# Final RMSNorm and the last two column chunks of an output projection, taken tile by tile

## The chip, the cores and the metric

The kernel runs on the 8 NeuronCores of one Trainium2 chip, each with its own share of the data; the cores don't speak with each other. The time is that of the device, in microseconds, of the slowest core. Each core has TensorE (PE), VectorE (DVE), ScalarE (ACT), GpSimd (POOL) and SyncE (SP). POOL's queue issues the weight loads, which convert f32 to bf16 on the way; SP's queue issues the other transfers.

## What is computed

One layer of a hybrid decoder: RMSNorm, a wide input projection, a Mamba-2 scan next to a gated short convolution, an output projection with a residual, and a final RMSNorm. What matters here is the end:

```
out = concat([y_ssd, y_sc], axis=-1) @ w_out      # (rows, 4096) @ (4096, 2048)
u = u + out                                       # residual, f32
y = u * rsqrt(mean(u * u, axis=-1) + 1e-5) * final_norm_w
```

A row of y can be normed only when all 2048 of its columns are there. A core has 1024 rows of prompt and 16 rows of samples, and all of w_out.

## The kernel before

An instruction stream is written down once, in program order. A small scheduler, `Sched`, works out from the keys that each operation reads and writes which operation must wait for which, and puts semaphore waits ahead of it. Every engine works off its own operations in the order of the program, and so do the issuing queues of POOL and SP: what stands behind a waiting transfer on the same queue waits too. `S.dma` is line 82, whoever calls it.

The output projection runs at the end, in two halves (`hp` 0 and 1). A half has four tiles of 128 rows, and the first half also a fifth one of 16 rows, the samples. Each tile has a row block in `out_acc` ([128, 5, 2048] f32, part of `s_big`), into which SP loads the residual rows (`xs`, `xsm`) first. The loads of the second half (line 1086) reuse the blocks of the first, so each waits for the store of the tile that was there; through the keys of `oacc_alias` each also waits for the load before it.

w_out is taken in 8 column chunks (`dc`) of 256 columns. A chunk, 4096 x 256, is 4 MB in HBM and 2 MB in bf16; it goes to one of two slots of `Wout` (the tile `s_Wp`), by a load on POOL's queue (line 1092). A load may begin when the matmuls of the chunk that had the slot are through. The first two chunks are issued ahead (`wo_pre`). For each chunk, all tiles of the half are taken in turn: a group of 32 matmuls (line 1097, 16 from `s_post` and 16 from `s_gi`, or 32 from `s_ysn` for the samples) sums into one of six PSUM banks, and VectorE adds the bank to the tile's block (line 1100). The work on the samples that must come first (`late_p7`) is called ahead of the fifth tile's first group.

After the eighth chunk a loop goes over the tiles (lines 1101 to 1114): VectorE clears a column of `ss` (1104), ScalarE squares the 2048 columns and sums them (1105), VectorE scales and adds epsilon (1107), ScalarE takes the root (328), VectorE the reciprocal (329) and multiplies the block by it and by the norm's weight in `s_Sf` (1110), and SP stores the block to `y_own` or `y_smp`.

Of the kernel before, what the change touches and what calls it, by code (L numbers as in the profile page):

```python
# [8 lines left out]
AF = mybir.ActivationFunctionType  # L9
ALU = mybir.AluOpType  # L10
AX = mybir.AxisListType

D = 2048
NE = 1056
OWN0 = 32
HALO0 = 16
EPS = 1e-5
# [166 lines left out]
def ck(name, idx, c0, c1, gran=128):  # L184
    return [(name, idx, q) for q in range(c0 // gran, (c1 - 1) // gran + 1)]


def build(debug=False):
# [30 lines left out]
    out_keys = []  # L219
    dbg_outs = {}  # L220

    with ExitStack() as es:
# [13 lines left out]
        out_acc = big[:, 0:20480].bitcast(F32).rearrange("p (t d) -> p t d", t=5)  # L236
        Wp = sb("Wp", [128, 16384], BF16)
        Wslot = [Wp[:, 2048 * s:2048 * (s + 1)].rearrange("p (k c) -> p k c", k=16) for s in range(NWS)]
        Wout = [Wp[:, 8192 * s:8192 * (s + 1)].rearrange("p (k c) -> p k c", k=32) for s in range(2)]
        post_t = sb("post", [128, 24, NE], BF16)  # L240
        post = [post_t[:, ct, :] for ct in range(24)]
# [14 lines left out]
        ysc = [ysc_t[:, f, :] for f in range(16)]  # L256
        Sf = sb("Sf", [128, 2048], F32)
# [29 lines left out]
        ss = sb("ss", [128, 8], F32)  # L287
# [17 lines left out]
        ysn = sb("ysn", [128, 32, 16], BF16)  # L305
# [4 lines left out]
        def bank(i):  # L310
            return ps[:, 512 * i:512 * (i + 1)]
# [4 lines left out]
        S = Sched(nc, sems)  # L316
        KPS = lambda i: ("ps", i)
# [9 lines left out]
        def rsqrt_ip(ap, keys):  # L327
            S.add("act", lambda e: e.activation(out=ap, in_=ap, func=AF.Sqrt), reads=keys, writes=keys)
            S.add("dve", lambda e: e.reciprocal(out=ap, in_=ap), reads=keys, writes=keys)
# [12 lines left out]
              reads=["a_bc0"], writes=["a_bc"])  # L342
# [5 lines left out]
        w_out_v = w_out.rearrange("(k p) c -> p k c", p=128)  # L348
# [47 lines left out]
        bctr = [0]  # L396
# [249 lines left out]
        for c in range(8):  # L646
            psm = bank(1)[:, 32 * c:32 * (c + 1)]
            S.add("pe", lambda e, c=c, psm=psm: e.matmul(psm, lhsT=triU, rhs=dtaP[:, c, :], start=True, stop=(c == 7)),
                  reads=["cm"] + dkeys, writes=[KPS(1)])
            for c2 in range(c + 1, 8):  # L650
                S.add("pe", lambda e, c2=c2, psm=psm: e.matmul(psm, lhsT=onesf, rhs=dtaP[:, c2, :], start=False, stop=(c2 == 7)),
                      reads=["cm"] + dkeys, writes=[KPS(1)])
# [4 lines left out]
              reads=smk + dkeys, writes=smk)  # L657
        xddP = [xdd, xdt]
        BtokP = [Btok, gi[:, 9216:9728]]
        for c in range(8):  # L660
            b = c % 2
            c0 = 128 * c
            for ct in range(16):
                S.add("pe", lambda e, ct=ct, c0=c0: e.transpose(out=xtok_ps[:, ct, :], in_=post[ct][:, c0:c0 + 128], identity=identb[:]),
                      reads=ck("post", ct, c0, c0 + 128) + ["identb"], writes=[KPS(2), KPS(3)])
            for g in range(4):
                S.add("pe", lambda e, g=g, c0=c0: e.transpose(out=btok_ps[:, g, :], in_=post[16 + g][:, c0:c0 + 128], identity=identb[:]),
                      reads=ck("post", 16 + g, c0, c0 + 128) + ["identb"], writes=[KPS(0)])
            xt3 = xtok_ps.rearrange("p c t -> p (c t)").rearrange("p (h q) -> p h q", h=32)
            S.add("dve", lambda e, b=b, c=c, xt3=xt3: e.tensor_tensor(out=xddP[b].rearrange("p (h q) -> p h q", h=32), in0=xt3,  # L670
                                                                     in1=sm[:, c, :].unsqueeze(2).to_broadcast([128, 32, 64]), op=ALU.mult),
                  reads=[KPS(2), KPS(3), ("sm", c)], writes=[("xddP", b)])
            S.add("act", lambda e, b=b: e.copy(out=BtokP[b], in_=btok_ps.rearrange("p g t -> p (g t)")), reads=[KPS(0)], writes=[("BtokP", b)])
            for g in range(4):
                S.add("pe", lambda e, g=g, b=b, c=c: e.matmul(bank(4 + g), lhsT=BtokP[b][:, 128 * g:128 * (g + 1)], rhs=xddP[b][:, 512 * g:512 * (g + 1)],
                                                              start=(c == 0), stop=(c == 7)),
                      reads=[("BtokP", b), ("xddP", b)], writes=[KPS(4 + g)])
        for g in range(4):
            S.add("dve" if g % 2 == 0 else "act", (lambda e, g=g: e.tensor_copy(out=Sf[:, 512 * g:512 * (g + 1)], in_=bank(4 + g))) if g % 2 == 0 else
                  (lambda e, g=g: e.copy(out=Sf[:, 512 * g:512 * (g + 1)], in_=bank(4 + g))),  # L680
                  reads=[KPS(4 + g)], writes=[("Sfq", g)])
# [122 lines left out]
        for j in range(16):  # L804
            bi = 4 + (j // 4) % 2
# [40 lines left out]
        def stkeys(k):  # L846
            return [kk for ct in range(16 + 4 * k, 20 + 4 * k) for kk in ck("post", ct, 0, NE)]
# [215 lines left out]
        gfbc = Sf  # L1063
# [3 lines left out]
        def junk_row(R):  # L1067
            return jrow[0:R, :]
        wo_ctr = [0]
        for hp in range(2):  # L1070
            tiles = [("o", 128, xs[1040 + 128 * i:1040 + 128 * (i + 1), :], y_own[128 * i:128 * (i + 1), :], i) for i in range(4 * hp, 4 * hp + 4)] + \
                    ([("s", 16, xsm, y_smp, None)] if hp == 0 else [])
            for ti, (kind, R, usrc, ydst, i) in enumerate(tiles):
                if hp == 1:
                    S.dma("sp", out_acc[0:R, ti, :], usrc, writes=[("oacc", ti)] + oacc_alias(ti))
            for dc in range(8):
                s = wo_ctr[0] % 2
                wo_ctr[0] += 1
                wk = [("W", 4 * s + q) for q in range(4)]
                if not (hp == 0 and dc in wo_pre):  # L1080
                    S.dma("pool", Wout[s][:], w_out_v[:, :, 256 * dc:256 * (dc + 1)], writes=wk)
                for ti, (kind, R, usrc, ydst, i) in enumerate(tiles):
                    if kind == "s" and dc == 0:
                        late_p7()
                    bi = bctr[0] % 6
                    bctr[0] += 1
                    pap = bank(bi)[0:R, 0:256]
                    for kt in range(32):
                        if kind == "s":
                            lhsT = ysn[:, kt, :]  # L1090
                            rk = [("ysn", kt // 16)]
                        else:
                            src = post[kt] if kt < 16 else ysc[kt - 16]
                            c0 = OWN0 + 128 * i
                            lhsT = src[:, c0:c0 + 128]
                            rk = ck("post", kt, c0, c0 + 128) if kt < 16 else ck("ysc", kt - 16, c0, c0 + 128)
                        S.add("pe", lambda e, kt=kt, lhsT=lhsT, pap=pap, s=s: e.matmul(pap, lhsT=lhsT, rhs=Wout[s][:, kt, :], start=(kt == 0), stop=(kt == 31)),  # L1097
                              reads=wk + rk, writes=[KPS(bi)])
                    oa = out_acc[0:R, ti, 256 * dc:256 * (dc + 1)]
                    S.add("dve", lambda e, oa=oa, pap=pap: e.tensor_tensor(out=oa, in0=oa, in1=pap, op=ALU.add), reads=[KPS(bi), ("oacc", ti)], writes=[("oacc", ti)])  # L1100
            for ti, (kind, R, usrc, ydst, i) in enumerate(tiles):
                b = ti % 2
                sscol = ss[0:R, 2 + b:3 + b]
                S.add("dve", lambda e, sscol=sscol: e.memset(sscol, 0.0), writes=[("ss", 2 + b)])  # L1104
                S.add("act", lambda e, ti=ti, R=R, sscol=sscol: e.activation(out=junk_row(R), in_=out_acc[0:R, ti, :], func=AF.Square, accum_out=sscol),  # L1105
                      reads=[("oacc", ti)], writes=[("ss", 2 + b), "jrow"] + stkeys(0))
                S.add("dve", lambda e, sscol=sscol: e.tensor_scalar(out=sscol, in0=sscol, scalar1=1.0 / D, scalar2=EPS, op0=ALU.mult, op1=ALU.add),
                      reads=[("ss", 2 + b)], writes=[("ss", 2 + b)])
                rsqrt_ip(sscol, [("ss", 2 + b)])
                S.add("dve", lambda e, ti=ti, R=R, sscol=sscol: e.scalar_tensor_tensor(out=out_acc[0:R, ti, :], in0=out_acc[0:R, ti, :], scalar=sscol,  # L1110
                                                                                        in1=gfbc[0:R, :], op0=ALU.mult, op1=ALU.mult),
                      reads=[("oacc", ti), ("ss", 2 + b), "Sf"], writes=[("oacc", ti)])
                ok = ("o", "y", hp, ti)
                S.dma("sp", ydst, out_acc[0:R, ti, :], reads=[("oacc", ti)], writes=[ok])
                out_keys.append(ok)
        S.flush(final_keys=out_keys)
    return nc, dbg_outs

# [85 lines left out]
```

How the kernel before makes its waits and increments, by code:

```python
        def run(engname, eng):  # L134
            seen = {}
            for op in per_eng[engname]:
                need = {}
                for di in op.deps:
                    d = ops[di]
                    k = semkey(d)
                    if d.ticket > need.get(k, 0):
                        need[k] = d.ticket
                for k, t in need.items():
                    if seen.get(k, 0) >= t:
                        continue
                    seen[k] = t
                    eng.wait_ge(getsem(k), t)
                ins = op.emit(eng)
                if op.dma:
                    ins.then_inc(sems["dma%d" % op.sem], 16)
                elif op.signal:
                    ins.then_inc(sems[op.eng], 1)
            if engname == "sp":
                need = {}
                for di in fin:
                    d = ops[di]
                    k = semkey(d)
                    need[k] = max(need.get(k, 0), d.ticket)
                for k, t in need.items():
                    eng.wait_ge(getsem(k), t)
```

## Time and profile before

| | us |
|---|---|
| median of 2 runs | 1970.46 (1968.62 to 1972.3) |
| the profiled execution | 1975.64 |
| its span on core 0, the slowest | 1974.1 |
| TensorE busy, share of the span | 1485.9, 75% |
| VectorE busy | 889.8, 45% |
| ScalarE busy | 641.1, 32% |
| output projection and final norm on core 0 | 1611 to 1974 |

The span reaches from a core's first to its last instruction. The busy shares are averages over stages with different limits, so for a change at the end only the views of that stretch count. The chain of waits is the chain of work that ended last, followed back from the last instruction. An idle time is put down to whatever ended it.

### The profile page before, as it was taken

What the parts mean: (1) busy time and instruction counts of PE and PEld (TensorE: products, weight loads), DVE (VectorE), ACT (ScalarE), POOL (GpSimd) and SP (SyncE); (2) the same over time, 40 slices, a digit from 0 to 9 for tenths busy, and PEclk for the clock granted to TensorE, in tenths of its full rate; (3) what the DMA queues carried; (4) which work ended last, traced back from release to release, by engine and by line L of the source; (5) the groups of instructions that cost most, each with busy time, mean ns of one, the idle gap of its engine ahead of it and who ended that gap; (6) DMA issues with size and microseconds to landing.
All of it is one profiled execution on the core that took longest, in us unless ns stands there. A gap on an engine that the chain in (4) does not pass through costs nothing.

```text
span 1974.1 us, 30464 instructions; the slowest of 8 cores (1947.9 to 1974.1 us)
## 1 busy us (share of the span) xinstructions
PE 1485.9 (75%) x11042; PEld 1025.5 (52%) x11042; DVE 889.8 (45%) x1987; ACT 641.1 (32%) x1362; POOL 202.5 (10%) x154
## 2 busy tenths in 40 slices
PE   1499615488877268776699799999999937995884
PEld 1244215255544156555456466666666625884774
DVE  3345553324554467775244755655653361113102
ACT  3344442134444445553344233333332101002001
POOL 2010000100100020111111111111111000010010
PEclk9999855689999656786799899999999967997897
DMA  9585031195640000001999799999999095989993
GB/s 205 84 75 54 0 136 41 15 122 50 60 42 1 1 5 1 2 1 34 156 145 150 106 106 156 158 160 155 168 146 97 1 181 71 112 106 194 160 128 104
DMA packets 375774, 182.08 MB, mean 92 GB/s; under 512 B 259965, under 2 KB 360573, under 8 KB 371146
## 3 DMA queue, kind: packets, MB, share of 16 engines
q0 software_dynamic: 323792, 98.71, 53.2%
q1 hardware_dynamic: 51834, 81.44, 14.7%
q8 instruction: 89, 1.46, 0.3%
q14 instruction: 59, 0.48, 0.1%
HBM read 252.03 MB, written 27.32 MB: 142 GB/s over the span
## 4 chain that ended last, share of the span: by engine, by line
PE 48%; DVE 18%; DMA 14%; ACT 12%; issue 7%; DVEq 1%; ACTq 0%; SPq 0%; POOLq 0%
PE ps L423 30%; PE ps L1097 8%; DMA s_Wp<-w_out 6%; DVE s_big L474 5%; DMA s_gi<-xs 3%; ACT s_gi L564 2%; DMA s_big<-xs 2%; DVE s_gi L367 2%; ACT s_big L469 1%; DVE s_post L865 1%; PE ps L557 1%; ACT s_post L477 1%; DVE s_big L1110 1%; DVE s_sacc L738 1%; DVE s_gi L670 1%
## 5 line engine op out<-in xcount | busy, mean ns | idle before, releaser
L423 PE MATMUL ps<-s_big,s_Wp 128*128 128x352 bf16 (+1 forms) x5632 | 921.1, 324 | 55.9 <-ACT s_gi L752 38.9
L423 PEld LDWEIGHTS ps<-s_big,s_Wp 128*128 128x128 bf16 x5632 | 554.1, 99 | 400.7 <-issue 64.2
L82 POOL DMA_DIRECT2D s_Wp<-w_in x124 | 141.6, 1147 | 1050.4 <-PE ps L423 746.5
L474 DVE SCALAR_TENSOR_TENSOR s_big<-s_big,s_cvec 128x1040 f32<-128x1040 f32 (+1 forms) x132 | 170.8, 1294 | 62.8 <-ACT s_big L469 53.6
L1097 PE MATMUL ps<-s_Wp,s_post 128*128 128x256 bf16 x1024 | 132.9, 287 | 75.1 <-DMA s_Wp<-w_out 68.4
L865 DVE SCALAR_TENSOR_TENSOR s_post<-s_Sf,s_xdts,s_post 128x128 f32<-128x128 f32 x256 | 89.8, 351 | 177.2 <-ACT s_post L863 150.1
L1097 PEld LDWEIGHTS ps<-s_Wp,s_post 128*128 128x128 bf16 x1024 | 103.7, 102 | 94.8 <-issue 78.7
L863 ACT ACTIVATE s_post<-s_post,s_decx 128x128 f32<-128x128 f32 x256 | 101.2, 395 | 154.3 <-DVE s_junk L869 142.6
L1100 DVE TENSOR_TENSOR s_big<-s_big,ps 128x256 f32<-128x256 f32 (+1 forms) x72 | 29.8, 419 | 268.7 <-PE ps L1097 241.9
L376 PE MATMUL ps<-s_identb,s_gi 128*128 128x128 bf16 (+1 forms) x272 | 30.4, 302 | 132.9 <-DVE s_ss L370 83.2
L1097 PE MATMUL ps<-s_Wp,s_gi 128*128 128x256 bf16 x1024 | 126.6, 278 | 0.0
L1105 ACT ACTIVATE s_post<-s_big 128x2048 f32<-128x2048 f32 (+1 forms) x9 | 17.2, 1909 | 295.0 <-DVE s_ss L1104 295.0
L1097 PEld LDWEIGHTS ps<-s_Wp,s_gi 128*128 128x128 bf16 x1024 | 102.7, 100 | 14.5
L477 ACT ACTIVATE s_post<-s_big 128x1040 bf16<-128x1040 f32 (+1 forms) x44 | 46.8, 1064 | 168.4 <-DVE s_big L474 164.1
L564 ACT ACTIVATE s_gi<-ps,s_negacs 128x128 bf16<-128x128 f32 x256 | 89.6, 366 | 26.3 <-PE ps L560 7.3
L376 PEld LDWEIGHTS ps<-s_identb,s_gi 128*128 128x128 bf16 (+1 forms) x272 | 26.5, 140 | 136.7 <-issue 136.7
L869 DVE SCALAR_TENSOR_TENSOR s_junk<-s_post,s_Sf 128x128 f32<-128x128 f32 x256 | 75.0, 293 | 29.2 <-DVE s_post L865 0.9
L557 PE MATMUL ps<-s_triLb,s_dth_all 128*128 128x128 bf16 x512 | 67.1, 264 | 16.9 <-ACT s_gi L564 16.8
L82 POOL DMA_DIRECT2D s_Wp<-w_out x16 | 26.8, 1676 | 364.9 <-PE ps L1097 291.1
L636 POOL TENSOR_TENSOR s_Sf<-s_Sf,s_sm 128x2048 f32<-128x2048 f32 x9 | 32.6, 3617 | 296.3 <-ACT s_sm L526 127.2
L560 PE MATMUL ps<-s_penb,s_identb 128*128 128x128 bf16 x256 | 62.9, 265 | 0.0
L557 PEld LDWEIGHTS ps<-s_triLb,s_dth_all 128*128 128x128 bf16 x512 | 49.6, 120 | 24.1 <-issue 23.4
(202 smaller groups left out, 1524.3 us busy)
## 6 DMA issues: line engine op xcount, KB each, us to landing
s_Wp<-w_in POOLq DMA_DIRECT2D x124, 512.0 KB, 10.3
s_Wp<-w_out POOLq DMA_DIRECT2D x16, 2048.0 KB, 19.6
s_gi<-xs SPq DMA_DIRECT2D x16, 1024.0 KB, 10.7
ssm_smp<-s_post SPq DMA_DIRECT2D x16, 1024.0 KB, 10.2
s_Sf<-scr SPq DMA_DIRECT2D x16, 512.0 KB, 15.2
s_big<-xs SPq DMA_DIRECT2D x8, 1024.0 KB, 10.6
y_own<-s_big SPq DMA_DIRECT2D x8, 1024.0 KB, 6.6
s_gi<-normw_bc SPq DMA_DIRECT2D x1, 1024.0 KB, 7.9
```

The costliest lines, as they stand in the source:

```text
L82: return self.add(eng, lambda e: e.dma_start(out=out, in_=in_, **kw), reads, writes, dma=True)
L376: S.add("pe", lambda e, kt=kt: e.transpose(out=ptr[:, kt, 0:R], in_=hnb[b][0:R, kt * 128:(kt + 1) * 128], identity=identb[0:R, 0:R]), read ...
L423: e.matmul(pap, lhsT=Wslot[s][:, kt, :], rhs=hnT[:, kt, c0:c1], start=(kt == 0), stop=(kt == 15)),
L474: lambda e, i=i: e.scalar_tensor_tensor(out=acc[rb][:, lo:hi], in0=raw[rb][:, i + lo:i + hi], scalar=cw(i, ct), in1=acc[rb][:, lo:hi], op0 ...
L477: S.add("act", lambda e: e.activation(out=dst[:, lo:hi], in_=acc[rb][:, lo:hi], func=AF.Silu), reads=ka, writes=ck("post", ct, lo, hi))
L557: S.add("pe", lambda e, h=h, hl=hl, outp=outp: e.matmul(outp, lhsT=dth[:, hl, h:h + 1].to_broadcast([128, 128]), rhs=triLb[:], start=(hl = ...
L560: S.add("pe", lambda e, outp=outp: e.matmul(outp, lhsT=identb[:], rhs=penb[:], start=False, stop=True), reads=["identb", "penb"], writes=[ ...
L564: S.add("act", lambda e, r=r, h=h, ab=ab: e.activation(out=decT[ab][:, r, :], in_=bank(4 + r // 4)[:, 128 * (r % 4):128 * (r % 4 + 1)], fu ...
L863: S.add("act", lambda e, j=j, b=b, k=k: e.activation(out=St[k][:, j, :], in_=St[k][:, j, :], func=AF.Identity, scale=decx[:, j, b:b + 1]), ...
L865: S.add("dve", lambda e, j=j, b=b, k=k, g=g: e.scalar_tensor_tensor(out=St[k][:, j, :], in0=Bc[k][:, 128 * g:128 * (g + 1)], scalar=xdts[: ...
L869: S.add("dve", lambda e, j=j, b=b, k=k, g=g: e.scalar_tensor_tensor(out=junk[:], in0=St[k][:, j, :], scalar=1.0, in1=Bc[k][:, 512 + 128 * ...
L1097: S.add("pe", lambda e, kt=kt, lhsT=lhsT, pap=pap, s=s: e.matmul(pap, lhsT=lhsT, rhs=Wout[s][:, kt, :], start=(kt == 0), stop=(kt == 31)), ...
```

## The change

The body of the chunk loop becomes three functions: `wout_load(hp, dc)`, which picks the slot and issues the load, `mm_group(tile, ti, dc, sl, wk)`, one tile's 32 matmuls and the addition, and `final_norm(tile, ti, hp)`, the norm and the store of one tile. Their operations are the same as before, in number, shape and keys. What differs is the order. Chunks 0 to 5 run as before, all tiles for each chunk. Then the loads of chunk 6 and 7 are written down, and for each tile its group of chunk 6, its group of chunk 7 and its norm and store follow each other.

```
-            for dc in range(8):
-                s = wo_ctr[0] % 2
-                wo_ctr[0] += 1
-                wk = [("W", 4 * s + q) for q in range(4)]
-                if not (hp == 0 and dc in wo_pre):
-                    S.dma("pool", Wout[s][:], w_out_v[:, :, 256 * dc:256 * (dc + 1)], writes=wk)
-                for ti, (kind, R, usrc, ydst, i) in enumerate(tiles):
-                    if kind == "s" and dc == 0:
+            for dc in range(6):
+                sl, wk = wout_load(hp, dc)
+                for ti, tile in enumerate(tiles):
+                    if tile[0] == "s" and dc == 0:
                         late_p7()
-                    ... (32 matmuls and the addition, now mm_group)
-            for ti, (kind, R, usrc, ydst, i) in enumerate(tiles):
-                ... (norm and store of one tile, now final_norm)
+                    mm_group(tile, ti, dc, sl, wk)
+            w6 = wout_load(hp, 6)
+            w7 = wout_load(hp, 7)
+            for ti, tile in enumerate(tiles):
+                mm_group(tile, ti, 6, *w6)
+                mm_group(tile, ti, 7, *w7)
+                final_norm(tile, ti, hp)
```

The new functions, cut to what isn't told above:

```
+        def wout_load(hp, dc):
+            sl = wo_ctr[0] % 2
+            wo_ctr[0] += 1
+            wk = [("W", 4 * sl + q) for q in range(4)]
+            if not (hp == 0 and dc in wo_pre):
+                S.dma("pool", Wout[sl][:], w_out_v[:, :, 256 * dc:256 * (dc + 1)], writes=wk)
+            return sl, wk
...
+        def final_norm(tile, ti, hp):
+            kind, R, usrc, ydst, i = tile
...
+            ok = ("o", "y", hp, ti)
+            S.dma("sp", ydst, out_acc[0:R, ti, :], reads=[("oacc", ti)], writes=[ok])
+            out_keys.append(ok)
```

## Rows read from the trace of the kernel before

**Rows 1.** The cores, slowest first: span and mean granted clock of TensorE.
```profile
core 0: 1974.1 us, clock 0.869
core 1: 1965.6 us, clock 0.870
```

**Rows 2.** Busy time by stretch on core 0; the first line names the columns.
```profile
core 0: us, PE busy (x) PEld busy (x) DVE busy (x) ACT busy (x) POOL busy (x), PEclk, DMA share, GB/s
1786.00:1825.00 39.00, 15.10 (x135) 13.01 (x134) 13.92 (x22) 11.03 (x15) 3.35 (x2) 0.75 1.04 204
1822.00:1827.00 5.00, 2.73 (x13) 1.90 (x14) 0.42 (x1) 0.00 (x0) 0.00 (x0) 0.50 1.25 219
1947.00:1974.00 27.00, 0.12 (x2) 0.00 (x0) 11.13 (x17) 8.82 (x12) 0.00 (x0) 0.60 0.38 155
```

**Rows 3.** The chain of waits, core 0: start, duration, what.
```profile
1814.60 10.14 DMA s_big<-xs
...
1843.22 9.48 DMA s_big<-xs
...
1899.87 17.34 DMA s_Wp<-w_out
...
1917.35 29.79 PE ps L1097 x256
```

**Rows 4.** Timeline of TensorE and POOL: start, duration, engine, operation, [idle before].
```profile
1750.13 1.91 PE L1097 MATMUL ps<-s_Wp,s_post 128*128 128x256 bf16 x16 [0.54 <-DMA s_Wp<-w_out]
1750.25 1.67 POOL L82 DMA_DIRECT2D s_Wp<-w_out  x1 [16.00 <-PE ps L1097]
...
1753.62 1.91 PE L1097 MATMUL ps<-s_Wp,s_post 128*128 128x256 bf16 x16
...
1764.19 3.66 PE L1097 MATMUL ps<-s_Wp,s_ysn 128*16 128x256 bf16 x32
...
1768.57 1.68 POOL L82 DMA_DIRECT2D s_Wp<-w_out  x1 [16.65 <-DMA s_Wp<-w_out]
...
1786.96 1.67 POOL L82 DMA_DIRECT2D s_Wp<-w_out  x1 [16.70 <-PE ps L1097]
...
1913.76 1.67 POOL L82 DMA_DIRECT2D s_Wp<-w_out  x1 [12.21 <-PE ps L1097]
```

**Rows 5.** Weight loads issued at 1750, 1787 and 1914: last column us to landing.
```profile
s_Wp<-w_out POOLq DMA_DIRECT2D x1, 2048.0 KB, 18.1
...
s_Wp<-w_out POOLq DMA_DIRECT2D x1, 2048.0 KB, 37.2
...
s_Wp<-w_out POOLq DMA_DIRECT2D x1, 2048.0 KB, 17.4
```

**Rows 6.** Timeline of the end: last matmuls, the four stores (first issue to last).
```profile
1945.21 1.91 PE L1097 MATMUL ps<-s_Wp,s_gi 128*128 128x256 bf16 x16
...
1953.18 16.57 SPq L82 DMA_DIRECT2D y_own<-s_big  x4
```

**Rows 7.** Timeline of TensorE after a long and after a short stop.
```profile
1824.27 3.57 PE L1097 MATMUL ps<-s_Wp,s_post 128*128 128x256 bf16 x16 [23.90 <-DMA s_Wp<-w_out]
...
1830.23 1.91 PE L1097 MATMUL ps<-s_Wp,s_post 128*128 128x256 bf16 x16
...
1883.12 2.80 PE L1097 MATMUL ps<-s_Wp,s_post 128*128 128x256 bf16 x16 [3.56 <-DMA s_Wp<-w_out]
...
1888.28 1.91 PE L1097 MATMUL ps<-s_Wp,s_post 128*128 128x256 bf16 x16
```

**Rows 8.** DMA queues, 1801 to 1812: kind, packets, MB, share of 16 engines.
```profile
q1 hardware_dynamic: 294, 2.19, 86.2%
q0 software_dynamic: 769, 0.39, 28.3%
```

**Rows 9.** DMA queues, 1824.2 to 1840.8.
```profile
q0 software_dynamic: 3452, 1.76, 87.3%
q1 hardware_dynamic: 257, 1.88, 30.1%
```

**Rows 10.** DMA queues, 1868 to 1883.
```profile
q0 software_dynamic: 4118, 2.10, 114.4%
```

More of the change, by code:

```diff
@@ L1069, in build, with mm_group @@
         wo_ctr = [0]
+        def wout_load(hp, dc):
[5 more added lines that the diff above has]
+            return sl, wk
+        def mm_group(tile, ti, dc, sl, wk):
+            kind, R, usrc, ydst, i = tile
+            bi = bctr[0] % 6
+            bctr[0] += 1
+            pap = bank(bi)[0:R, 0:256]
+            for kt in range(32):
+                if kind == "s":
+                    lhsT = ysn[:, kt, :]
+                    rk = [("ysn", kt // 16)]
+                else:
+                    src = post[kt] if kt < 16 else ysc[kt - 16]
+                    c0 = OWN0 + 128 * i
+                    lhsT = src[:, c0:c0 + 128]
+                    rk = ck("post", kt, c0, c0 + 128) if kt < 16 else ck("ysc", kt - 16, c0, c0 + 128)
+                S.add("pe", lambda e, kt=kt, lhsT=lhsT, pap=pap, sl=sl: e.matmul(pap, lhsT=lhsT, rhs=Wout[sl][:, kt, :], start=(kt == 0), stop=(kt == 31)),
+                      reads=wk + rk, writes=[KPS(bi)])
+            oa = out_acc[0:R, ti, 256 * dc:256 * (dc + 1)]
+            S.add("dve", lambda e, oa=oa, pap=pap: e.tensor_tensor(out=oa, in0=oa, in1=pap, op=ALU.add), reads=[KPS(bi), ("oacc", ti)], writes=[("oacc", ti)])
@@ new lines, in final_norm @@
+        def final_norm(tile, ti, hp):
+            kind, R, usrc, ydst, i = tile
+            b = ti % 2
+            sscol = ss[0:R, 2 + b:3 + b]
+            S.add("dve", lambda e: e.memset(sscol, 0.0), writes=[("ss", 2 + b)])
+            S.add("act", lambda e: e.activation(out=junk_row(R), in_=out_acc[0:R, ti, :], func=AF.Square, accum_out=sscol),
+                  reads=[("oacc", ti)], writes=[("ss", 2 + b), "jrow"] + stkeys(0))
+            S.add("dve", lambda e: e.tensor_scalar(out=sscol, in0=sscol, scalar1=1.0 / D, scalar2=EPS, op0=ALU.mult, op1=ALU.add),
+                  reads=[("ss", 2 + b)], writes=[("ss", 2 + b)])
+            rsqrt_ip(sscol, [("ss", 2 + b)])
+            S.add("dve", lambda e: e.scalar_tensor_tensor(out=out_acc[0:R, ti, :], in0=out_acc[0:R, ti, :], scalar=sscol,
+                                                          in1=gfbc[0:R, :], op0=ALU.mult, op1=ALU.mult),
+                  reads=[("oacc", ti), ("ss", 2 + b), "Sf"], writes=[("oacc", ti)])
+            ok = ("o", "y", hp, ti)
+            S.dma("sp", ydst, out_acc[0:R, ti, :], reads=[("oacc", ti)], writes=[ok])
+            out_keys.append(ok)
@@ L1075, in build @@
                     S.dma("sp", out_acc[0:R, ti, :], usrc, writes=[("oacc", ti)] + oacc_alias(ti))
-            for dc in range(8):
-                s = wo_ctr[0] % 2
-                wo_ctr[0] += 1
-                wk = [("W", 4 * s + q) for q in range(4)]
-                if not (hp == 0 and dc in wo_pre):
-                    S.dma("pool", Wout[s][:], w_out_v[:, :, 256 * dc:256 * (dc + 1)], writes=wk)
-                for ti, (kind, R, usrc, ydst, i) in enumerate(tiles):
-                    if kind == "s" and dc == 0:
-                        late_p7()
[L1085 to L1100, printed above, removed]
@@ L1101, in build @@
-            for ti, (kind, R, usrc, ydst, i) in enumerate(tiles):
[L1102 to L1115, printed above, removed]
```

## The prediction

> **What bounds the kernel now.** I read the cores first [rows 1]: core 0 sets the span with 1974.1 us, core 1 is 8.5 us behind. The changed code is only the output projection with its final norm, which on core 0 runs from 1611 us to the end, so everything before stands as it is and I argue on core 0 alone. The table of stretches [rows 2] shows two weak places in that stage: between 1786 and 1825 us TensorE is busy 15.1 of 39 us, and from 1947 to the end it does nothing for 27 us while VectorE and ScalarE norm the last four tiles one after another. The chain of waits [rows 3] names what sets each: in the first place four loads of residual rows, each waiting for the one before (10.1 us the first, 9.5 the last, 38.1 from 1814.60 to 1852.7), later every second weight chunk (a wait of 17.3 us on w_out), then 29.8 us of matmuls that need no load, then the norms.
>
> So in the second half the stage is bound by loading weights, with two slots: a chunk may be loaded only when the matmuls of the chunk two before it are through. One tile's group of a chunk takes 3.49 us (1750.13 to 1753.62), the 16-row group 3.7 to 3.8, a chunk therefore 17.7 us in the first half and 14.0 in the second [rows 4]. A load alone takes 17.3 to 18.1 us from issue to landing and lands 14.0 us behind its predecessor when both are queued (chunk 6 at 1917.2, chunk 7 at 1913.76 + 17.4 = 1931.2) [rows 3, 5]. The reader is to see that in the second half loading (about 17 us) is longer than computing (14 us): whatever leaves the queue of weight loads empty there comes back as time.
>
> **What is removed.** The four norms of the second half stand in a row after the last matmul: the last group ends at 1947.1, the first store starts at 1953.18, the fourth is issued by 1969.75, 16.57 us later, and 4.35 us after that the span ends [rows 6]. One norm is about 5.4 us (three norms and one issue of some 0.4 us make the 16.57). With one norm per tile between groups, three of them lie beside matmuls: a tile's two groups last 7.0 us, a norm with its two additions about 6.2 us (1947.1 to 1953.18 is 6.1), so VectorE, in order, keeps up. Behind the norm on VectorE stands the next tile's addition, for which one of six PSUM banks waits; 6.2 is less than 7.0, so that costs nothing. Gain, if the matmuls ended when they do now: 16.2 us. In the first half the same move brings the small y_smp store forward, and behind it on SP's queue the four residual loads.
>
> **What is added: a wait for two chunks at once.** Tile 0 does its chunk 6, and the next thing on TensorE is its chunk 7. Now four tiles' work on chunk 6 covers the load of chunk 7. After the change one group does. The load of chunk 7 can't start earlier, since its slot is freed by chunk 5 as before.
>
> *First half.* Chunk 7 is issued at 1750.25 and lands 18.1 us later, at 1768.4 [rows 4, 5]. TensorE works from 1750.1 to 1753.6 and then stands for 15.0 us. From 1768.6 nine groups remain: 7 x 3.49 + 2 x 3.8 = 32.0 us. After a long stop the granted clock is at its lower level, 0.50, and one group ran 1824.27 to 1830.23, 6.0 us instead of 3.5 [rows 2, 7]; so + 2.4. TensorE ends the half at 1803.0, 16.8 us later than now (1786.2).
>
> *The slots at the turn.* Both slots are held until the 16-row tile is through: chunk 0 of the second half can be issued only at about 1799.8 (now 1768.57 [rows 4]) and chunk 1 at 1803.6 (now 1786.96). The weight queue stands empty from 1768.4 to 1799.8, 31 us. This isn't lost in full, because at present the four 1 MB stores of y run beside a weight load, which then needs 37.2 us instead of 17 [rows 5]: in 1801 to 1812 the weight queue moved only 0.39 MB while the hardware queue moved 2.19 MB [rows 8]. In the new order the first three stores leave at 1780.7, 1787.7 and 1794.7, in the empty time, and only the fourth (1801.6) overlaps. The y_smp store leaves at 1803.0 + 6.2 = 1809.2 and the first residual load at 1809.7, now 1814.60 [rows 3]: 4.9 earlier, the chain of four then ends at 1848 instead of 1852.8.
>
> *The loads of the second half.* Rates of the weight queue: alone 2.10 MB in 15 us, 0.14 MB/us; beside residual loads 1.76 MB in 16.6 us, 0.106 MB/us; beside stores of y, at worst, 0.035 MB/us [rows 8, 9, 10]. I take 0.093 for the one store that is left, between the two ends, because it stands alone. Data flow about 2.5 us after issue. Chunk 0: 0.19 MB until 1803.6, 0.46 beside the store until 1808.5, 0.46 alone until 1811.7, then 1.0 MB at 0.106 = 9.4 us: lands at 1821.1. Chunk 1 stands behind it and takes 2.1 / 0.106 = 19.8 us: 1840.9. Chunk 2 (issued at 1838.4): 0.75 MB until 1848, then 1.35 / 0.14 = 9.6: 1857.5.
>
> *Matmuls of the second half.* Chunk 0 runs 1821.4 to 1837.8 (14.0 + 2.4), chunk 1 1841.2 to 1856.7 (14.0 + 1.5 for a short stop, as 1883.12 to 1888.28 is 5.2 instead of 3.5 [rows 7]), chunk 2 1857.7 to 1871.7. The load of chunk 3, issued at 1857.3, lands at 1874.7: chunk 3 until 1890.4. Chunk 4 has landed by then: until 1904.4. Chunk 5, issued at 1891.0, lands at 1908.4: until 1924.1. Chunk 6 has landed, and its first group ends at 1927.6. Chunk 6 now starts at 1917.35 [rows 3], so the middle costs 6.8 us.
>
> *The end.* Chunk 7 is issued at 1924.7, lands at 1942.1; seven groups, 24.4 + 2.4 for the clock: 1969.1. Then addition and norm 6.1, issue 0.4, the rest 4.35: 1979.9. From the start of chunk 6 the tail is 55.8 us against 56.8 now (1917.35 to 1974.1): of the 16.2 us of norms that leave the path, 14.7 go to the wait for chunk 7 and most of the rest to the clock. Removing three norms buys about 1.0 us.
>
> **Sum.** + 6.8 - 1.0 = + 5.8 us on a span of 1974.1. The profiled execution took 1975.6 us, so it would take 1981.4; it stands 5.2 above the median of the runs shown (1970.46), and on that median the forecast is 1976 us, 0.3% slower. Core 1 would need 8.5 us more loss than core 0 to take over.
>
> **A rule against the row.** While residual loads ran, the weight queue sent 3452 packets in the time of 257 of the hardware queue, 13 to 1, and both moved about the same bytes [rows 9]. The Trainium skill, "DMA: Bandwidth & Descriptors", section on queues, rings and completion order, says that each engine takes turns between the queues with work, a packet from each. By that rule strictly, a small-packet queue would nearly stand still while the other is fed; 13 to 1 says it does so only part of the time.
>
> **Rivals.**
> 1. *The weight queue stalls beside the hardware queue.* Each residual load costs the weights its full 1 MB at 0.2 MB/us (2.19 MB in 11 us [rows 8]), 5 us of a period of 9.5. The weight rate is then 0.066 MB/us: chunk 0 lands at 1827, chunk 1 at 1853 instead of 1841, and all later is 12 us late: 1988. For it speaks the store stretch, against it [rows 9]. At the worst rate throughout, 0.035, chunk 0 lands at 1840, chunk 1 at 1861, + 19 to 20: 1995. This is the side slower than before, and it decides from a rate below about 0.09. For more than 2% it would have to cost 34 us beyond my sum, more than its worst rate gives. The rule above, taken strictly, is this rival, and would make it 1988 or more. Chance 0.25.
> 2. *The turn costs nothing.* The loads at the turn run as fast as alone once the stores are out of their way (chunk 0 at 1799.8 + 17.3 = 1817.1, chunk 1 14.0 later at 1831), and the earlier residual chain lets the second half go on: chunk 6 starts at or a little before 1917. With 1.0 from the tail and up to 6 at the turn: 1964 to 1969. For it: today's residual chain holds TensorE until 1852.8; against it, [rows 9]. Chance 0.2.
> 3. *The change does what it says.* Chunk 7 is there when tile 0 wants it, and the norms vanish: - 16.2 us, 1954. It would need the load of chunk 7 to be issued some 14 us earlier, which its slot forbids; only a last wait that falls between chunks 5 and 6 could help. Chance 0.05.
> 4. *The forecast*, 1970 to 1983: chance 0.5.
>
> **How the numbers follow.** The likeliest is 1976. The range leaves out rival 3 and the far half of rivals 1 and 2: 1965 to 1989. A measurement of this kernel tells 2% (39 us) from no change. Of the cases none reaches 39 us either way; 0.01 for faster and 0.04 for slower stand for prices that I haven't seen.
>
> **What would show it.** In the profile after: a stop of TensorE of some 15 us after the first group of chunk 6 in both halves, ended by the w_out load; weight loads of the second half issued in a pair at about 1800 and 1804; three stores of y before 1800; the first residual load at about 1810; norms beside matmuls, with one alone at the end; the granted clock at 0.5 after each stop. The forecast is wrong if chunk 7 lands soon after the first group of chunk 6, if the pair at the turn lands much outside 1821 and 1841, or if additions queued behind a norm make TensorE wait for a bank.

## The result

The changed kernel took 1991.56 us, median of 23 runs; the kernel before, in 22 runs beside them, 1974.22. The ratio is 1.0085, with a 95% interval of 1.0063 to 1.0107: slower by 12 to 21 us, some 16.8. The forecast was 1976 on a base of 1970.5, 5.5 slower, and its range ended at 1989. The side was right and the main mechanism is in the trace, but one term of the sum was 9 us short. Some executions of either kernel, up to 2110 us long, ran at a lower granted clock on one die; they count in the medians, and every ratio in this document leaves them out.

The profiled execution of the changed kernel, slowest core 3:

```profile
core 0: 1962.9 us, clock 0.880
core 1: 1981.1 us, clock 0.870
...
core 3: 1987.8 us, clock 0.864
```

Its chain of waits from chunk 7 of the first half on, without the pieces under 1 us between them (start, duration, what):

```profile
1746.15 15.06 DMA s_Wp<-w_out
1761.34 34.15 PE ps L1093 x288
1796.20 48.12 DMA s_Wp<-w_out
1844.46 15.81 PE ps L1093 x128
...
1935.73 14.89 DMA s_Wp<-w_out
1950.76 26.24 PE ps L1093 x224
```

The chain is made of weight loads and matmuls alone; before, residual loads stood in it [rows 3]. The second piece, 288 matmuls, is nine groups in one stretch, as the new order has them; in front of it and of the last piece, seven groups, stands the load of chunk 7, of which one group's work covers 3.5 us. The third, 48.1 us, is the load of chunk 1 at the turn between the halves. TensorE's stops and their ends, from its timeline:

```profile
1761.34 3.57 PE L1093 MATMUL ps<-s_Wp,s_post 128*128 128x256 bf16 x16 [12.26 <-DMA s_Wp<-w_out]
...
1825.10 3.21 PE L1093 MATMUL ps<-s_Wp,s_post 128*128 128x256 bf16 x16 [29.62 <-DMA s_Wp<-w_out]
...
1844.46 3.21 PE L1093 MATMUL ps<-s_Wp,s_post 128*128 128x256 bf16 x16 [3.92 <-DMA s_Wp<-w_out]
...
1950.76 3.52 PE L1093 MATMUL ps<-s_Wp,s_post 128*128 128x256 bf16 x16 [12.26 <-DMA s_Wp<-w_out]
```

The two queues, POOL with the weights and SP with the rest. The pair at the turn is issued 3.5 us apart; the stores of y leave every 7 us in both halves (four in 21.5 and 21.3 us), three of them ahead of the pair:

```profile
1746.15 1.67 POOL L82 DMA_DIRECT2D s_Wp<-w_out  x1 [15.99 <-PE ps L1093]
1792.70 1.68 POOL L82 DMA_DIRECT2D s_Wp<-w_out  x1 [44.88 <-PE ps L1093]
1796.20 1.67 POOL L82 DMA_DIRECT2D s_Wp<-w_out  x1 [1.81 <-PE ps L1093]
...
1773.55 21.50 SPq L82 DMA_DIRECT2D y_own<-s_big  x4
1801.43 0.33 SPq L82 DMA_DIRECT2D y_smp<-s_big  x1
1801.97 33.58 SPq L82 DMA_DIRECT2D s_big<-xs  x4
1962.15 21.29 SPq L82 DMA_DIRECT2D y_own<-s_big  x4
```

Busy time by stretch, with the columns of [rows 2]:

```profile
1761.00:1797.00 36.00, 34.13 (x288) 28.67 (x288) 14.13 (x26) 9.71 (x13) 2.48 (x2) 0.93 0.25 90
1802.00:1825.00 23.00, 0.00 (x0) 0.00 (x0) 0.00 (x0) 0.00 (x0) 0.00 (x0) 0.50 1.16 210
...
1951.00:1977.00 26.00, 25.98 (x224) 22.39 (x222) 10.28 (x18) 6.62 (x9) 0.00 (x0) 0.94 0.21 85
1977.00:1988.00 11.00, 0.00 (x0) 0.00 (x0) 3.10 (x5) 2.21 (x3) 0.00 (x0) 0.70 0.44 182
```

The norms are hidden as meant: ScalarE and VectorE work beside 26 us of unbroken matmuls, and 11 us instead of 27 are left at the end. What that saves is lost in the stops above: the one before chunk 7 in the second half, and the turn, where from 1802 to 1825 no engine works and the granted clock is at 0.50.

All eight cores do the same work, so I also cut each core's output projection into five steps and took the median over the cores of the profiled execution. The steps run between issues on POOL's queue, landings, TensorE's last matmul and the end. "c7" is chunk 7 of the first half in the first two rows, of the second half in the last three; c0 and c1 are the first chunks of the second half.

| step, us | before, core 0 | forecast, core 0 | before, median | after, median |
|---|---|---|---|---|
| issue of c7 to issue of c0 | 18.3 | 49.5 | 17.7 | 47.0 |
| issue of c0 to landing of c1 | 55.6 | 41.1 | 53.0 | 49.8 |
| landing of c1 to landing of c7 | 107.0 | 101.2 | 108.2 | 102.6 |
| landing of c7 to the last matmul | 16.0 | 27.0 | 14.4 | 26.9 |
| last matmul to the end | 27.0 | 10.8 | 27.0 | 10.8 |
| issue of c7 to the end | 223.8 | 229.7 | 217.9 | 240.5 |

(Medians don't add up exactly.) One row is off by more than 3 us: the second. The single profiled executions stand 22.6 us apart here, the timed runs 16.8; which core is the slowest, and by how much, changes from run to run.

### The profile page after: what moved, and what is told of

Its sections match the earlier page's. It is cut to its first block, busy times and chain, and to the rows that moved or that the text cites. A ratio compares the mean times of both kernels' runs of the same rounds, so it can differ in the third digit from the quotient of the medians.

```text
span 1987.8 us, 30457 instructions; the slowest of 8 cores (1961.7 to 1987.8 us)
## 1 busy us (share of the span) xinstructions
PE 1492.6 (75%) x11042; PEld 1029.8 (52%) x11042; DVE 889.7 (45%) x1987; ACT 641.0 (32%) x1362; POOL 202.5 (10%) x154
## 3 DMA queue, kind: packets, MB, share of 16 engines
q1 hardware_dynamic: 51834, 81.44, 13.1%
## 4 chain that ended last, share of the span: by engine, by line
PE 50%; DVE 16%; DMA 15%; ACT 11%; issue 7%; DVEq 1%; ACTq 0%; SPq 0%; POOLq 0%
PE ps L423 30%; PE ps L1093 10%; DMA s_Wp<-w_out 8%; DVE s_big L474 5%; DMA s_gi<-xs 3%; ACT s_gi L564 2%; PE ps L557 2%; ACT s_big L469 1%; DVE s_post L865 1%; DVE s_gi L367 1%; ACT s_post L477 1%; DVE s_sacc L738 1%; DVE s_gi L670 1%; ACT s_big L750 1%; ACT s_gi L362 1%
## 5 line engine op out<-in xcount | busy, mean ns | idle before, releaser
L863 ACT ACTIVATE s_post<-s_post,s_decx 128x128 f32<-128x128 f32 x256 | 101.2, 395 | 147.0 <-DVE s_junk L869 142.7
L82 POOL DMA_DIRECT2D s_Wp<-w_out x16 | 26.8, 1676 | 381.3 <-PE ps L1093 308.2
```

Of the source, the lines that this page charges most:

```text
L82: return self.add(eng, lambda e: e.dma_start(out=out, in_=in_, **kw), reads, writes, dma=True)
L863: S.add("act", lambda e, j=j, b=b, k=k: e.activation(out=St[k][:, j, :], in_=St[k][:, j, :], func=AF.Identity, scale=decx[:, j, b:b + 1]), ...
```

## The experiments

Two theories at first. The first: holding two slots costs, at the turn above all, where the weight queue is empty for 30 us and then gets two loads at once beside the residual loads. The second: the loss lies elsewhere, in the wait for chunk 7 at the end, in the norms between the groups, or in something that the pair of loads does to itself. All kernels here compute everything except where their expectation says otherwise. The ratios are against the kernel before, timed on the same chip.

### One half at a time

The changed order in the first half only:

```
+            if hp == 0:
+                ... (chunks 6 and 7 tile by tile, with the norm)
+            else:
+                ... (eight chunks, then the norms, as before)
```

> The last two chunks are taken tile by tile, with the norm, in the first half only; the second half is as in the kernel before. Theory (the loss sits at the turn, where both slots are held until the first half ends, so the two weight loads of the second half start together beside the residual loads): nearly the whole loss is here, and a little more, +15 to +22 us, ratio 1.008 to 1.011; the pair of loads at the turn takes about 28 to 32 us and 43 to 49 us from issue to landing, as in the changed kernel. Rival (the turn has slack today, since TensorE waits there for residual rows anyway, and the loss is the wait for chunk 7 in the second half): +0 to +6 us, ratio 1.000 to 1.003.

Measured: ratio 1.0073 (1.0039 to 1.0108), 14.4 us. The steps, medians over the cores: 47.3, 49.6, 99.3, 15.2, 26.9. Chunks 0 and 1 landed after 28.6 and 46.1 us. So the first half alone loses nearly as much as both, a little under what I wrote.

The same in the second half only:

> The same in the second half only; the first half is as in the kernel before. Theory (the wait for chunk 7, 12 to 15 us, and the clock eat what the three hidden norms give): -4 to +1 us, ratio 0.998 to 1.0005, with one stop of TensorE of 12 to 15 us after the first group of chunk 6 and one norm left behind the last matmul. Rival (the wait is the larger): +8 to +15 us, ratio 1.004 to 1.008.

Measured: ratio 0.9925 (0.9892 to 0.9957). In the profile the issue of c7 to the end is 214.1 us against 217.9, 3.8 less: 27.1 from the landing of chunk 7 to the last matmul (+12.7) and 10.9 behind it (-16.1). The stop before chunk 7 was 7.9 to 14.4 us over the cores, on some shorter than I wrote. The timed runs give more than the profile, 15 us by the ratio, about 8 by the medians of the runs that the ratio uses (1962.9 against 1970.6). The sign follows from the steps; the size beyond -4 isn't explained. Nor do the halves add up: 14.4 us lost in the first and 15 gained in the second would leave nothing, and both together lose 16.8. In the profiles they do better, +20.3 and -3.8 against +22.6.

### Norms between the groups, or not

Matmuls in the changed order, all norms behind the last tile:

```
             for ti, tile in enumerate(tiles):
                 mm_group(tile, ti, 6, *w6)
                 mm_group(tile, ti, 7, *w7)
-                final_norm(tile, ti, hp)
+            for ti, tile in enumerate(tiles):
+                final_norm(tile, ti, hp)
```

> The changed kernel with its matmuls in the changed order (chunk 6 and 7 tile by tile), but all norms and stores behind the last tile, as in the kernel before. Complete. Theory (the loss is the holding of two slots and the wait for chunk 7; the norms between groups cost nothing and hide 16 us at the end): slower than the changed kernel by 16 us at the end and some more at the turn, because the stores of y then stand beside the pair of weight loads; ratio 1.018 to 1.028 against before, TensorE's stops before chunk 7 unchanged at 12 to 15 us. Rival (norms between groups are what costs): ratio 1.000 to 1.005.

Measured: ratio 1.0212 (1.0198 to 1.0226), as the theory had it. From the last matmul to the end 27.0 us instead of 10.8; at the turn 53.7 instead of 49.8 us from the issue of chunk 0 to the landing of chunk 1, because the stores of y now stand beside the pair. The stops before chunk 7 are unchanged in the first half (11.9 to 13.8 us over the cores); in the second they are 5.7 to 12.0, less than I wrote, and the step from its landing to the last matmul is the same 26.7 us. So the norms between the groups are worth about 1.3% (1.0212 against 1.0085), and the order of the matmuls alone costs 2.1%.

The reverse, norms between the groups without holding a slot longer:

```
-            for dc in range(6):
+            for dc in range(7):
...
-            w6 = wout_load(hp, 6)
             w7 = wout_load(hp, 7)
             for ti, tile in enumerate(tiles):
-                mm_group(tile, ti, 6, *w6)
                 mm_group(tile, ti, 7, *w7)
                 final_norm(tile, ti, hp)
```

> Both halves: chunks 0 to 6 as before, and only in chunk 7 each tile's group is followed by its norm and store. No slot is held longer than before. A group is 3.5 us and a norm 5.4, so the norms lag: after the last matmul some 12 of 22 us stay. Theory (the loss of the changed kernel comes from holding the slots, not from the norms between the groups): -10 us in the second half and up to -14 at the turn, because residual loads start earlier, ratio 0.986 to 0.995. Rival (additions queued behind a norm on VectorE make TensorE wait for a bank): ratio 1.000 or more, with stops of TensorE of several us that VectorE ends.

Measured: ratio 0.9911 (0.9876 to 0.9945), faster by some 17 us. Its timeline at the end, core 4:

```profile
1926.87 1.91 ACT L1103 ACTIVATE s_post<-s_big 128x2048 f32<-128x2048 f32 x1 [136.88 <-DVE s_ss L1102]
...
1932.23 17.73 SPq L82 DMA_DIRECT2D y_own<-s_big  x4
...
1932.65 1.91 ACT L1103 ACTIVATE s_post<-s_big 128x2048 f32<-128x2048 f32 x1 [3.22 <-DVE s_ss L1102]
...
1934.67 1.91 PE L1093 MATMUL ps<-s_Wp,s_gi 128*128 128x256 bf16 x16
```

The first square starts at 1926.87, 9.7 us ahead of the last matmul's end (1936.6). The norms follow each other every 5.8 us, and 17.8 us instead of 27 are left behind the matmuls. TensorE never waited for a bank. At the turn nothing is gained: chunk 0 takes 24.4 us instead of 15.8, since stores of y now start while it is loading, and the issue of chunk 0 to the landing of chunk 1 is 54.9 us against 53.0. The stores that leave sooner meet the weight load that is in flight. As with the second half alone, the profile gives less than the timed runs: from the issue of c7 to the end 209.2 us against 217.9, 8.7 less.

### What slows the pair at the turn

The forecast had the pair done 41.1 us after the first issue; it was 49.8. Without the residual loads of the second half:

```
             for ti, (kind, R, usrc, ydst, i) in enumerate(tiles):
-                if hp == 1:
-                    S.dma("sp", out_acc[0:R, ti, :], usrc, writes=[("oacc", ti)] + oacc_alias(ti))
+                pass
```

> The changed kernel without the four residual loads of the second half; the blocks of the second half start from what the first half left in them, so the second half's rows of y are not u + out. Theory (bytes of the hardware queue cost the weight queue their own time, some 3.5 us a MB): chunk 0 of the second half lands 17 to 21 us after its issue instead of 27 to 32 (one store of y is still beside it), chunk 1 28 to 33 after its own instead of 43 to 49, and TensorE's stop at the turn is 15 to 18 us instead of 25 to 30. Rival (two weight loads issued together slow each other, or all cores loading at the same moment do): the landings stay at 28 and 45.

Measured in the profiled execution, the only one of this kernel: chunk 0 lands after 23.3 us (19.7 to 27.1 over the cores), later than I wrote, and chunk 1 after 33.2 (31.7 to 34.7); first issue to last landing is 36.6 us. On core 2, the two weight loads and their times to landing (last column):

```profile
1785.43 1.68 POOL L82 DMA_DIRECT2D s_Wp<-w_out  x1 [45.22 <-PE ps L1093]
1788.92 1.67 POOL L82 DMA_DIRECT2D s_Wp<-w_out  x1 [1.81 <-PE ps L1093]
...
s_Wp<-w_out POOLq DMA_DIRECT2D x1, 2048.0 KB, 24.7
...
s_Wp<-w_out POOLq DMA_DIRECT2D x1, 2048.0 KB, 31.7
```

Here chunk 1 lands 10.5 us behind chunk 0 (1820.6 against 1810.1), less than the 14.0 of two loads in a row [rows 3 to 5], as if the two shared a part of the way. On four cores it is 10.4 to 11.7 us, with chunk 0 after 24.7 to 27.1; on the other four 14.4 to 16.3, with chunk 0 after 19.7 to 21.9. So two loads issued 3.5 us apart overlap on some cores and not on others, which moves chunk 0 but hardly the end of the pair (35.2 to 38.2 us); why the cores differ stays open. The four residual loads cost the pair 49.8 - 36.6 = 13.2 us, 3.3 us a MB. The rival, a pair that slows itself or all cores in step, falls as the main cause: chunk 1 is near where the theory put it. The stop at the turn was 17.0 to 24.5 us, wider than I wrote, because of chunk 0.

The same taken from the kernel before:

> The kernel before without the four residual loads of the second half; the second half's rows of y are not u + out. The stores of y are still beside chunk 1's load. Theory (3.5 us a MB): chunk 1 takes 28 to 34 us, chunk 2 28 to 32 instead of 39 to 46; and the turn's waits on VectorE are gone. Stage from the first weight load to the end 5 to 12 us shorter than in the kernel before. Rival (only the residual loads slow weights, the stores don't): chunk 1 at 17 to 20 us.

Measured in the profiled execution, again the only one: chunk 1 after 31.1 us (26.8 to 35.9), chunk 2 after 30 to 33 instead of 39 to 46; the stage was 7.0 us shorter (368.9 against 375.9). In [rows 5] the load of chunk 1 took 37.2 us beside the stores of y, and I had taken the rate beside stores, 0.035 MB/us at worst [rows 8], for a price of their own. Without any residual load it still takes 27 to 36, so the stores do slow it, but the two loads together, from the issue of chunk 1 to the landing of chunk 2, need 44.5 us on core 0 (56.5 before). Two loads alone are 17.3 + 14.0 = 31.3 us, which leaves 13.2 us for 4 MB of stores, 3.3 us a MB. Core 0 is the lowest of the eight: they need 44.5 to 47.4 us, in the median 46.3, which gives 3.3 to 4.0 us a MB and 3.8 in the median. So a store costs a weight load about as much as a residual load does, or somewhat more.

Four more loads of 1 MB, which nobody waits for, in the steady part of the second half of the kernel before:

```
+                if hp == 1 and dc == 3:
+                    for x in range(4):
+                        S.dma("sp", stage_f[:, 2128:4176], xs[1040 + 128 * x:1168 + 128 * x, :], reads=[("oacc", 3)],
+                              writes=ck("acc", 0, 0, 1064) + ck("acc", 1, 0, 1064))
```

> The kernel before, complete, with four more loads of 1 MB on the hardware queue, one after the other, into rows that nobody reads, from the end of chunk 3 of the second half on, where TensorE waits for weights only. It measures the price of a MB beside weight loads by itself. Theory (about 3.5 us a MB): +10 to +14 us, ratio 1.005 to 1.007, weight loads of chunks 5 and 6 at 20 to 25 us instead of 16 to 19. Rival (the forecast's rate, 0.106 against 0.14 MB/us, 2.3 us a MB): +5 to +9 us, ratio 1.0025 to 1.0045. Second rival (the weight queue only loses what the engines lack, and has slack): no change.

Measured: ratio 1.0040 (1.0023 to 1.0056), 7.9 us, with the loads of chunks 4 to 6 at 24, 31 and 22 us on core 1. The landing of chunk 1 to the landing of chunk 7 grew from 108.2 to 120.2 us in the median, 12.0 us or 3.0 a MB. The timed runs give 2.0 us a MB, which is the rival's number, and the profile the theory's. These runs don't settle which it is: the profiled execution took 1984.0 us and is the longest of the five in the ratio, whose median is 1972.7.

The residual loads moved ahead, into the empty time of the weight queue:

```
+            if hp == 0 and ti >= 1:
+                r0 = 1040 + 128 * (4 + ti - 1)
+                S.dma("sp", out_acc[:, ti - 1, :], xs[r0:r0 + 128, :], writes=[("oacc", ti - 1)])
```

> The changed kernel, complete, with the residual loads of the second half moved: each is issued in the first half right behind the next tile's store of y, without a wait for the residual load before it. Three of the four then fall into the time in which the weight queue is empty. Theory (the loss at the turn beyond the forecast is the residual loads beside the pair of weight loads): chunk 0 lands after 17 to 24 us, chunk 1 after 32 to 38, and the kernel is 8 to 14 us faster than the changed one, ratio 1.001 to 1.005 against before. Rival (the pair, or all cores in step): landings of 28 and 45 stay, ratio 1.008.

Measured: ratio 1.0061 (1.0040 to 1.0081), 2.4 thousandths or 5 us less than the changed kernel, not the 8 to 14 that I wrote; the intervals overlap. The pair needed 43.5 us instead of 49.8, and chunk 1 landed after 40.0 instead of 46.3; chunk 0 landed no sooner than in the changed kernel (30.0 against 29.4). I had counted on three of the loads falling into the empty time, but a residual load stands behind the next tile's store: on core 2 they left at 1777.5, 1784.7, 1791.9 and 1800.4, with the pair at 1789.1 and 1792.6. About 3 MB, the last store among them, stayed beside the pair, and 36.6 + 2 x 3.3 = 43.2 is near the 43.5 measured.

### A slot more

```
+        Wout.append(post_t[:, 16:24, :].rearrange("p a b -> p (a b)")[:, 0:8192].rearrange("p (k c) -> p k c", k=32))
...
-            sl = wo_ctr[0] % 2
+            sl = wo_ctr[0] % 3
```

> The changed kernel with a third weight slot, laid over rows of the post tile that are free once the samples are done, and the scratch row of the squares moved elsewhere. Chunk 7 can then be loaded while chunks 5 and 6 are computed. Theory (what the changed order lacks is cover for a load, so a slot gives it back): no stop before chunk 7 in either half, the first load of the second half is issued about 30 us earlier, and the norms are hidden: -30 to -60 us against before, ratio 0.97 to 0.985. Rival (the order itself costs, through VectorE or the transfers, not the slots): within 10 us of before.

Measured: ratio 0.9839 (0.9800 to 0.9877), faster by 32 us than before and by some 48 than the changed kernel; in the profile the stage is 22.0 us shorter than before (353.9 against 375.9). TensorE's stops on core 5, the slowest:

```profile
1803.82 3.57 PE L1095 MATMUL ps<-s_Wp,s_post 128*128 128x256 bf16 x16 [15.98 <-DMA s_Wp<-w_out]
...
1824.96 3.57 PE L1095 MATMUL ps<-s_Wp,s_post 128*128 128x256 bf16 x16 [4.48 <-DMA s_Wp<-w_out]
...
1876.53 3.57 PE L1095 MATMUL ps<-s_Wp,s_post 128*128 128x256 bf16 x16 [6.66 <-DMA s_Wp<-w_out]
...
1903.63 3.57 PE L1095 MATMUL ps<-s_Wp,s_post 128*128 128x256 bf16 x16 [7.44 <-DMA s_Wp<-w_out]
```

The stop before chunk 7 is gone in the first half; in the second it is still 7.4 us, so I was too bold there: the weight queue is by then behind, with three loads in it at the turn (issued at 1771.0, 1774.5 and 1788.5, the first landed at 1803.7). Three slots with the norms left at the end weren't run, so how much of the 32 us is the slot and how much the hidden norms isn't shown.

Three versions that put the parts together. Three slots, residual loads early, and one or two chunks tile by tile in the second half:

> Complete, all that helped together: three weight slots, residual loads early, the norm per tile in the last chunk of the first half, and in the last two chunks of the second. Theory (a load is covered at every chunk, and nothing of the hardware queue stands beside the loads at the turn): no stop of TensorE over 10 us behind the first half, ratio 0.97 to 0.98 against before. Rival (with three slots the stage is bound by the weight queue, at about 15 us a chunk plus the hardware queue's bytes): 0.98 to 0.985, hardly less than the third slot alone, with stops between chunks ended by the w_out loads.

> Three slots, early residual loads, norm per tile in chunk 7 only, in both halves. Complete. Against the version that took the last two chunks of the second half tile by tile: theory (with a third slot the wait for chunk 7 is 7 to 10 us there, and the norms in one chunk leave 12 us at the end instead of 6): equal within 4 us, ratio 0.981 to 0.986. Rival (the stage is bound by the weight queue, which ends at the same moment; then what counts is the work behind the last landing, 4 groups and 12 us against 7 groups and 6 us): 3 to 6 us faster, ratio 0.979 to 0.982.

Two slots, norm in chunk 7 only, residual loads early:

> Two slots, no slot held longer: norm and store per tile in chunk 7 only, in both halves, with the residual loads of the second half each issued behind the next tile's store. Complete. Theory (3.5 us a MB wherever it stands, so moving the residual loads helps only where TensorE waits for the rows): 0 to 6 us faster than the same without the early loads, ratio 0.988 to 0.992. Rival (residual loads now stand beside the stores of y and the load of chunk 1, and delay it): slower than without them, 0.992 to 0.996.

Measured: 0.9838 (0.9808 to 0.9868), 0.9835 (0.9821 to 0.9848) and 0.9944 (0.9926 to 0.9961). With three slots all variants end some 32 us ahead of the kernel before, equal within their intervals, and how the norms lie makes no difference that these runs show. The rival of the first expectation had the ratio: with two chunks tile by tile TensorE still stops for a weight load at the turn, up to 17.3 us, and for 6.9 to 9.9 us before the last chunk. With the norm in chunk 7 alone no stop behind the turn is longer than 5.8 us, so there the loads alone don't set the pace. The last is the rival's case too: early residual loads meet the load of chunk 0 and 1 (60.5 us from the first issue to the landing of chunk 1, against 54.9) and give it back later (100.0 against 103.8); against the version without them the intervals overlap. The fastest, with three slots and the norm in chunk 7 alone, took 1932.2 us where the kernel before took 1965.6.

## Why the prediction was wrong

**Held: the wait for chunk 7.** Forecast 15.0 us of stop in the first half and 14.7 in the second; the trace has 12.3 and 12.3 on core 3, 11.5 to 14.7 over the cores. Nine groups were to take 34.4 us with the clock's share; they took 34.15.

**Held: the end.** 27.0 us from the landing of chunk 7 to the last matmul (26.9) and 10.8 behind it (10.8). What the hidden norms give, 16.2 us, goes to this wait, with 3.7 us left over.

**Held: both slots held at the turn.** The issue of chunk 0 was put 49.5 us behind that of chunk 7; it was 47.0. Three stores left ahead of it, and the chain of residual loads began 9.3 us after chunk 0's issue (forecast 9.9).

**Held: VectorE keeps up.** No bank was waited for. One more term, from the landing of chunk 1 to that of chunk 7, held as well: 101.2 against a measured 102.6.

**Failed: the loads of the second half.** The step is the rate of the weight queue beside the residual loads, 0.106 MB/us: "Chunk 1 ... takes 2.1 / 0.106 = 19.8 us: 1840.9", the same rate for the rest of chunk 0, and with it the 0.093 beside the store. The pair was to take 41.1 us; it took 49.8. By the landings chunk 0 came 8 us late (29.4 us after its issue, forecast 21.3) and chunk 1 20.4 us behind it, as forecast; but both loads are in the queue together, so the rate has to be taken over the pair. By the prediction's own rates a pair without residual loads would have taken 34.1 us (an estimate: 0.65 MB in the first 8.7 us, the rest at 0.14); without them it took 36.6. So the residual loads were to cost 7.0 us and cost 13.2, which is 6.2 of the 8.7 us, and 2.5 are in the loads and the store themselves.

Against the kernel before, the forecast gained 14.5 us in this step and the trace shows 3.2: 11.3 us of difference, which is the miss. 8.7 of it are the pair, and 2.6 come from arguing on core 0, where the step had taken 55.6 us before and not 53.0. The forecast time also stood on a base of two runs, 1970.5, where the 22 runs gave 1974.2; that is 3.8 of the 15.6 us between 1976 and 1991.6.

Two readings made the rate too high. It came from one window of 16.6 us [rows 9]; in the changed kernel the weight queue moved 2.09 MB in 23 us and 1.58 MB in 19.3 us, 0.091 and 0.082 (DMA queues of core 3, 1802 to 1825 and 1825 to 1844.3: kind, packets, MB, share of 16 engines):

```profile
q0 software_dynamic: 4095, 2.09, 82.7%
q1 hardware_dynamic: 400, 2.75, 33.4%
...
q0 software_dynamic: 3102, 1.58, 75.1%
q1 hardware_dynamic: 287, 2.10, 30.3%
```

And I held the slow stretch with stores [rows 8] for a dearer kind of traffic, out of whose way the new order would put three stores. By the profiles a MB costs the weight queue 3.0 to 3.3 us if it is a load and 3.3 to 4.0 if it is a store, so the stores moved away are worth little more than the same bytes of anything else. The runs without residual loads, with extra loads and with early ones give 3.3, 3.0 and, within half a us, the sum that 3.3 predicts. The page of the profile has a price of this size in one row, which I hadn't used: the time of the hardware queue's packets as a share of 16 engines' span.

```profile
q1 hardware_dynamic: 51834, 81.44, 13.1%
```

0.131 x 1987.8 / 81.44 = 3.2 us a MB. It is a mean over the kernel: the two windows of the pair give 2.8, [rows 8] 4.3 and [rows 9] 2.7. So it gives the size of the price and not its last digit.

**The rivals.** The first, weights that stall beside the hardware queue, is what happened, with 3.3 us a MB instead of its 5: chunk 1 lands 49.8 us after the first issue where it had 53 and the forecast 41. It had a chance of 0.25, and I let [rows 9] outvote [rows 8] and [rows 5] because it was the nearest row; the range should have reached to its bound at 1995. The Trainium skill ("DMA: Bandwidth & Descriptors", section on queues, rings and completion order) has an engine take turns between the queues a packet at a time, and a packet typically hold some 9 to 17 descriptors. The prediction took one of the profile's packets for such a packet, and that reading was wrong or at least not shown: the 4095 packets of the weight queue above are 0.51 KB each, single rows of 256 bf16 columns. If each row is a descriptor, 11 of them to one of the other queue (3102 to 287), or 13 [rows 9], is what the rule would give. The trace then agrees with it, but no row shows where a packet ends. The other two rivals fell: the turn did cost, and chunk 7 was not there.

**Core 0.** I argued on the slowest core, whose first half was 11 us slower than the others' (169.4 us from its first weight load to the issue of chunk 7, median 158.0) in the kernel before, so for reasons that have nothing to do with the change. The table above shows that its steps forecast the typical core well except for the one. But 223.8 us was the tail of a distribution and not the kernel's usual stage, and the 2.6 us named above went with it.

## What to carry to other kernels

With two buffers, a step that holds both at once takes the cover from the next load: what it hides must be worth more than a load less the work that is left to cover it, here 12 us a time, and the place where both come free together costs again. Overlap a tail within the last buffer's turn (0.9911) before reaching over two (1.0085), and look for rows that are free late in the kernel as a third buffer (0.984, with the norms hidden too). Price a MB beside another queue from more than one window (here the mean engine time in the page's queue rows came closer than the rate in the nearest window), and don't expect that moving it in time makes it cheaper unless the queue is empty where it goes.

## What was new about the chip

Loads of 1 MB on the hardware queue cost a weight load that runs beside them 3.0 to 3.3 us a MB in the profiled executions (13.2 us for 4 MB at the turn, 12.0 for 4 MB in the steady part, where the timed runs show 7.9), and stores 3.3 to 4.0 (13 to 16 us for 4 MB over the eight cores). Two weight loads issued 3.5 us apart on POOL's queue don't always run one behind the other: without residual loads the second landed 10.4 to 11.7 us behind the first on four cores and 14.4 to 16.3 on the other four, where two issued 14 us apart landed 14.0 apart. And the same loads at the same place differ between cores and executions by more than the terms of such a sum: chunk 1 of the kernel before took 27.8 to 39.1 us over the eight cores.
